# Four transfers of two blocks each, instead of one of eight, for the gate buffers of a hybrid decoder layer

### What is the reference?

```python
hn = rmsnorm(x, norm1_g)
xa, ga, q, k, v, r, gl, za, zb = split_in(hn @ w_in)
...
ya = jax.nn.gelu(ga, approximate=False) * ha            # Hawk branch
...
o = rmsnorm(o, gla_norm_g).astype(x.dtype).reshape(B, T, GLA_HEADS * GLA_DV)
yb = o * jax.nn.silu(r)                                 # GLA branch
m = jax.nn.sigmoid(za) * (ya @ w_pa) + jax.nn.sigmoid(zb) * (yb @ w_pb)
x = x + m @ w_out
x = x + peer(rmsnorm(x, norm2_g), peer_wq, peer_k1, peer_k2, peer_u, peer_v)
```

### What was edited?

Each of the three buffers is brought back by four transfers of two blocks, each with a semaphore of its own, and VectorE waits for the transfer that holds the block it needs next. The transfers of `zsb` are issued one by one behind the roundings of every second block of the GLA output, instead of all at once behind the last.

```diff
-    sig_stored, zsa_in, sr_in, zsb_in = (sem(n) for n in ("sig_stored", "zsa_in", "sr_in", "zsb_in"))
+    sig_stored = sem("sig_stored")
+    zsa_in, sr_in, zsb_in = ([sem(f"{n}{i}") for i in range(KT // 2)] for n in ("zsa_in", "sr_in", "zsb_in"))
@@ ScalarE
-            def from_dram(dst, first, done):
-                act.dma_start(dst[:, :, :], s_dram[first:first + KT, :, :].rearrange("k p t -> p k t")
-                              ).then_inc(done, 16)
+            def from_dram(dst, first, done, i):
+                act.dma_start(dst[:, 2 * i:2 * i + 2, :],
+                              s_dram[first + 2 * i:first + 2 * i + 2, :, :].rearrange("k p t -> p k t")
+                              ).then_inc(done[i], 16)
 
             act.wait_ge(tile_done, N_PA)
-            from_dram(zsa, 0, zsa_in)
+            for i in range(KT // 2):
+                from_dram(zsa, 0, zsa_in, i)
@@
-            from_dram(sr, KT, sr_in)
+            for i in range(KT // 2):
+                from_dram(sr, KT, sr_in, i)
@@
             for k in range(KT):
                 act.wait_ge(ya_done, KT + k + 1)
                 A(y2_hi[:, k, :], o[:, k, META:], ACT.Copy).then_inc(yhi_done, 1)
+                if k % 2:
+                    from_dram(zsb, 2 * KT, zsb_in, k // 2)
             act.wait_ge(small_out, 32)
-            act.wait_ge(ya_done, 2 * KT)
-            from_dram(zsb, 2 * KT, zsb_in)
@@ VectorE
-            dve.wait_ge(zsa_in, 16)
             for m in range(KT):
                 n = N_PA + m
+                dve.wait_ge(zsa_in[m // 2], 16)
@@
-                    dve.wait_ge(sr_in, 16)
+                    dve.wait_ge(sr_in[h], 16)
@@
-            dve.wait_ge(zsb_in, 16)
             for m in range(KT):
                 n = N_PB + m
+                dve.wait_ge(zsb_in[m // 2], 16)
```

### What does the profiler show before the change?

The page is one execution under the profiler, slowest core; times in us unless marked ns, Lnnn a source line. Parts: engine busy times, 40 slices in busy tenths (PEclk is TensorE's granted clock), DMA queues, the critical chain, the costliest instruction groups (busy, mean ns, idle before and its releaser), DMA issues.

```text
span 2267.9 us, 39562 instructions
## 1 busy us (share of the span) xinstructions
PE 2220.2 (98%) x14908; PEld 2152.9 (95%) x14908; DVE 1480.8 (65%) x3516; ACT 650.6 (29%) x815; POOL 1237.7 (55%) x929
## 2 busy tenths in 40 slices
PE   8999999999999999999999999999999999999997
PEld 7899999999999999999999999999999999999996
DVE  6431743686765476878888887421367787777777
ACT  3211423563111011223222232322333333333322
POOL 4444342354555456577787877772136565656551
PEclk9999999999999999999999999999999999999998
DMA  6345354647998756774444444444698989898973
GB/s 211 105 144 162 113 161 155 202 149 255 298 327 283 240 161 210 213 214 131 131 131 130 131 131 130 126 130 128 246 344 307 340 304 341 295 348 299 343 229 124
DMA packets 294803, 477.54 MB, mean 211 GB/s; under 512 B 32928, under 2 KB 206112, under 8 KB 292400
## 3 DMA queue, kind: packets, MB, share of 16 engines
q1 hardware_dynamic: 203008, 285.84, 39.8%
q10 hardware_dynamic: 54832, 123.04, 14.7%
q0 software_dynamic: 36864, 67.45, 8.9%
HBM read 394.59 MB, written 148.75 MB: 240 GB/s over the span
## 4 chain that ended last, share of the span: by engine, by line
PE 91%; DVE 5%; DMA 1%; ACT 1%; issue 1%; ACTq 0%; DVEq 0%; SPq 0%; POOL 0%; POOLq 0%
PE ps L523 59%; PE ps L781 26%; PE ps L625 1%; DMA sr<-sig_scratch 1%; PE ps L737 1%; PE ps L679 1%; PE ps L701 1%; DVE rstd L1489 0%; PE ps L691 0%; PE ps L652 0%; PE ps L562 0%; PE ps L586 0%; DVE h_lo L1196 0%; DVE attn L1294 0%; DVE zed L1283 0%
## 5 line engine op out<-in xcount | busy, mean ns | idle before, releaser
L1576 DVE TENSOR_TENSOR w_lo<-w_raw,w_hi 128x1024 fp32r<-128x1024 f32 x242 | 296.6, 1225 | 394.5 <-ACT w_hi L1063 393.8
L468 POOL DMA_INDIRECT gate_table<-g_sum,g_idx x384 | 417.7, 1088 | 151.7 <-issue 128.8
L1063 ACT ACTIVATE w_hi<-w_raw 128x1024 fp32r<-128x1024 f32 x242 | 256.5, 1060 | 816.1 <-PE ps L523 522.7
L523 PE MATMUL ps<-n_lo,w_hi 128*128 128x288 f32 x2048 | 438.5, 294 | 0.0
L523 PE MATMUL ps<-n_hi,w_lo 128*128 128x288 f32 x2048 | 435.9, 294 | 0.0
L523 PE MATMUL ps<-n_hi,w_hi 128*128 128x288 f32 x2048 | 435.1, 293 | 0.3 <-POOL w_lo L450 0.3
L447 POOL TENSOR_SCALAR w_hi<-w_raw 128x1024 fp32r<-128x1024 f32 x110 | 128.6, 1169 | 473.1 <-issue 353.3
L781 PE MATMUL ps<-c_hi,w_lo 128*128 128x448 f32 x1024 | 371.7, 363 | 0.0
L781 PE MATMUL ps<-c_lo,w_hi 128*128 128x448 f32 x1024 | 371.1, 362 | 0.0
L781 PE MATMUL ps<-c_hi,w_hi 128*128 128x448 f32 x1024 | 368.9, 360 | 1.0 <-issue 0.8
L523 PEld LDWEIGHTS ps<-n_hi,w_lo 128*128 128x128 f32 x2048 | 329.5, 187 | 0.0
(11 more groups left out here) (282 smaller groups left out, 3196.9 us busy)
## 6 DMA issues: line engine op xcount, KB each, us to landing
value_rows<-in_down SPq DMA_DIRECT2D x128, 512.0 KB
w_raw<-in_up SPq DMA_DIRECT2D x128, 512.0 KB
w_raw<-in_down SPq DMA_DIRECT2D x128, 512.0 KB
w_raw<-in_trunk SPq DMA_DIRECT2D x96, 512.0 KB
act_scratch<-ast ACTq DMA_DIRECT2D x128, 288.0 KB, 2.2
gate_table<-zeros SPq DMA_DIRECT2D x32, 896.0 KB, 8.2
c_act<-act_scratch ACTq DMA_DIRECT2D x16, 1792.0 KB, 17.0
c_gate<-gate_table ACTq DMA_DIRECT2D x16, 1792.0 KB, 22.2
```

The costliest lines, as they stand in the source:

```text
L468: nc.gpsimd.indirect_dma_start(g_cells, bass.IndirectOffsetOnAxis(ap=idx, axis=0), gate, None).then_inc(scattered, 16)
L523: last = nc.tensor.matmul(ps[:, 2 * p + a, 0:w], wt[:, k, :], act[:, k, t0 + a * w:t0 + (a + 1) * w], start=k == 0 and part == 0, stop=k = ...
L1063: A(w_hi[j % 2][:, :, :], w_raw[j][:, :, :], ACT.Copy).then_inc(d_hi_done, 1)
L1576: V.tensor_tensor(w_lo[j % 2][:, :, :], w_raw[j][:, :, :], f(w_hi[j % 2][:, :, :]), ALU.subtract).then_inc(d_lo_done, 1)
```

### How long did it take before?

| what | before |
|---|---|
| time, median of 3 (lowest to highest) | 2269.7 us (2269.32 to 2269.72) |
| the profiled execution: its time, its span | 2269.72 us, 2267.9 us |
| TensorE (PE) busy | 2220.2 us, 98% |
| VectorE (DVE) busy | 1480.8 us, 65% |
| ScalarE (ACT) busy | 650.6 us, 29% |
| GpSimd (POOL) busy | 1237.7 us, 55% |
| mean granted clock of TensorE | 0.991 |
| chain that ended last | PE 91%, DVE 5%, DMA 1%, ACT 1% |

### What happened to the run time?

New time over old: 0.9981, so close to no change.

| | before | after |
|---|---|---|
| median (lowest to highest) | 2269.51 us (2266.62 to 9551.56, 22 runs) | 2265.47 us (2261.02 to 2270.28, 22 runs) |
| ratio, 95% interval | | 0.9981 (0.9975 to 0.9987) |
| the profiled execution: its time, its span | 2269.72 us, 2267.9 us | 2267.99 us, 2266.2 us |
| TensorE busy, VectorE busy | 2220.2 us, 1480.8 us | 2221.2 us, 1478.9 us |

The 9551.56 us is one disturbed run, which the ratio leaves out. The median fell by 4.0 us (the ratio says 4.3, from 2.9 to 5.7). The part ahead of this stage, the same work in every version, ended between 527.7 and 532.0 us in the eleven traces of this document, so moments of two traces are compared here from one common event, the start of the last y_lo ahead of the stage (the last low part of the Hawk branch). It stands at 528.18 in the trace of before and at 530.21 in that of after.

What follows compares the result with a forecast made beforehand. TensorE was taken as the bound, so only its standstills and slow clock count: 5.0 us from product 7 starting earlier plus 2.9 us from the clock holding, sum 7.9, gave 2261.9 us, range 2259.8 to 2266.

Steps and rivals of the forecast that it cites:

- The pieces land in turn, the first near 535, and the 2.71 us go: First gate buffer: first piece there near 535, mix 0 runs before product 2 wants its PSUM pair; TensorE's 2.71 us wait goes.
- VectorE starts its first reciprocal 2.5 us earlier: VectorE's first reciprocal can start when ScalarE's root is done, 540.76, instead of behind mix 0 and 1 at 543.3.
- VectorE's second wait, 2.49 us, goes too: VectorE's wait for the whole second gate buffer, 2.49 us, disappears.
- Mix 5 ends 5.0 us earlier: VectorE's mix 5, for which product 7 waits, ends at 578.5; product 7 starts near 578.6, 5.0 us gained.
- 0.8 us of the wait are left, and the clock holds: 2.9 us more: TensorE's 3.07 us wait ahead of product 7 shrinks to 0.8, so the half clock behind it goes: 2.9 us more.
- The third buffer gives nothing, and issues may make it slower: Earlier third buffer gains nothing; nine extra issues and that buffer could delay weight loads or roundings: 2274 us; slower 0.03.
- a clock drop that stays: A more likely miss: the half clock behind the wait ahead of product 7 remains, 2265 us; no chance of its own given.

### Why the time fell by half of what was predicted

Predicted were 2261.9 us and a gain of 7.9; measured were 2265.47 us and 4.0. The main cause of the 4.0 us is that TensorE no longer waits for the first gate buffer ahead of product 2 (2.71 us before, none after). TensorE's and GpSimd's rhythm moves 2.7 us earlier with it, and VectorE's mix 5 by 2.95 us. In the traces, the main cause of what is missing is that VectorE fell into step behind `w_lo`, the low parts of the weight tiles that GpSimd makes, so that the wait ahead of product 7 stayed at 3.08 us. In the medians that wait is the smaller part: two versions whose traces have no wait there took 2264.09 and 2264.89 us, 1.4 and 0.6 us under the change.

Moments are counted here from the start of the last y_lo ahead of the stage, the last low part of the Hawk branch, since the part before it varies; the stretch runs from there to the end of product 7. It took 64.7 us before, and 60.7 us in both traces of the change.

- **The pieces land in turn, the first near 535, and the 2.71 us go.** Right, with a smaller margin. The first piece landed 7.0 us behind its issue (532.84 to 539.86), where 4.5 was forecast, still before TensorE wanted the pair back. With the first buffer in pieces alone, the ratio was 0.9991 (0.9982 to 1.0), and with the second alone 0.9986 (0.9977 to 0.9996), so in time the shares of the two buffers cannot be told apart.
- **VectorE starts its first reciprocal 2.5 us earlier.** This step failed. ScalarE does the root that the reciprocal needs, and ScalarE issues the transfers. Eight pieces and the 36 KB of hidden state held it until 543.43; counted from the last y_lo its table load came 7.8 us later than before, and the root 2.7 us later. The reciprocal started 15.3 and 14.2 us behind the last y_lo in two traces, 15.0 before. With three pieces and the hidden state issued behind the root it started at 12.6, and so it did with the hidden state alone moved.
- **VectorE's second wait, 2.49 us, goes too.** The wait went, but the scaling pair now stood beside GpSimd's w_lo and took 3.77 us; the second of its two instructions took 2.96 us, until just behind the end of w_lo, where it takes 0.82 alone. The Trainium skill, page "SBUF — State Buffer", section "SBUF: two separate sides", says that GpSimd and a VectorE instruction with two SBUF inputs need one shared port pair, that whoever starts first holds it for the whole instruction, and that the other is blocked. The scaling reads `o` and `rstd`, and this trace agrees, with 2.96 us against 0.82.
- **Mix 5 ends 5.0 us earlier.** This step failed too: it ended 2.95 us earlier. The sum took VectorE's own work as fixed and put GpSimd at nothing, although a gating pair that takes 1.43 us alone took 3.28 us beside w_lo in the trace of before. The same 2.95 came with the first buffer alone in pieces, although VectorE there waited for the whole second one as before: three traces with the reciprocal at 13.3, 14.2 and 15.3 us have mix 5 at 52.4. What binds them is w_lo, which TensorE's tiles release: it stretched a scaling pair to 2.5 us in the last cycle too. With GpSimd's four w_lo held until VectorE had gated each head, and nothing else changed, mix 5 came at 49.5, the wait ahead of product 7 fell to 0.19 us, and the kernel took 2262.15 us, ratio 0.9964 (0.9952 to 0.9976); the reciprocal came at 13.0 in its trace, so VectorE was less late there as well. With the same hold on the kernel before, mix 5 came 2.7 us earlier without any change of a transfer and with the reciprocal as late as before, but no gain in time could be told (0.9997, 0.9986 to 1.0008). What lets w_lo get in first in the change is that the root is late against TensorE's tiles, which come 2.7 us earlier. In the two traces of the change w_lo began 4.2 and 5.6 us behind the first reciprocal; it began 7.1 us behind it where VectorE stayed ahead, with the hidden state alone or three pieces with it issued behind the root, and mix 5 then came at 49.3, 6.0 us earlier than before and more than forecast.
- **0.8 us of the wait are left, and the clock holds: 2.9 us more.** The wait was 3.08 us and the granted clock fell again, to 0.71 in the 3.4 us behind it, between the levels of 1.2 and 2.4 GHz; product 7 took 8.3 us where 6.4 is usual and 9.3 were taken before. So 1.0 of the 2.9 us came back. The term was also too sure: with the first buffer alone in pieces an equal wait of 3.08 us was followed by a granted clock of 1.00, and product 7 took 6.7 us. The Trainium skill, page "TensorE: Matmul & The Clock Gate", part 1, section "What's actually happening", says that the watch on TensorE's activity runs freely and does not start with the kernel; by that, equal waits can end either way, and these two traces agree.
- **The third buffer gives nothing, and issues may make it slower.** In the traces of before and after, every VectorE instruction that reads the third buffer waited for TensorE and none for the transfer, so the third gave nothing. The issues did cost, at the root and not at the weight loads or the roundings that were named.

The measured 2265.47 us is also close to the 2265 that was named for a clock drop that stays, but not by its way: that had 5.0 us from mix 5 and nothing from the clock, and the traces have 2.95 and 1.0. That the two agree is luck, and 2265.47 lies near the slow end of the range of 2259.8 to 2266.

One piece stays open. With no wait at all, three pieces and the hidden state issued behind the root, the stretch was 8.6 us shorter than in the trace of before, while the median fell by 5.2 (2264.09 against 2269.25). About 1 us of the difference was lost behind product 7, where the rest of the execution took 1677.8 us instead of 1676.8. The rest is most likely that the 64.7 us of the traced execution are not what the kernel before always takes. An estimate from the traces: with the earliest last y_lo of all traces (527.7) and the shortest rest (1676.7), an execution with 64.7 us between them takes 2269.1 us or more, but 8 of the 22 runs of the kernel before took less. In the same way 60.7 us give at least 2265.1 us for the change, and 9 of its 22 runs took less, five of them 2261.0 to 2261.4. So the half clock, and in the change perhaps the place behind w_lo, seem to come in a part of the executions only. That is not shown, since the kernel before was traced once and the change twice, and none of the fast executions is among them.

### What carries over to other kernels?

Before splitting a transfer, look at what the engine that issues it does next: here nine issues, most of them made while earlier transfers were in flight, took 10.4 us of ScalarE in the trace of the change, and one small transfer moved behind the urgent operation gave that operation its place back. When a wait is removed, VectorE meets another phase of GpSimd's work, so read which of its operations would now run beside GpSimd's; the same instructions moved a point on the critical path by 3 us. A half clock behind a wait is worth its price only in the executions where it falls, so one trace prices it too high or too low.

### What did the runs show of the hardware?

- The issue of a transfer takes longer while earlier ones are in flight. The pieces of `sr` took 0.48 us for the first and 5.43 us for the other three while `zsa` was in flight, and 1.41 us for those three when they were issued later. The issue of the 36 KB hidden state took 2.31 and 2.04 us in the two traces of the change, 6.16 us with the first buffer alone in pieces, and 0.36 and 0.48 us behind the root. The bytes in flight do not settle it: behind two whole buffers the same issue took 2.01 us in the kernel before, and 3.39 us there with GpSimd held back.
- GpSimd's w_lo makes a VectorE scaling of 0.82 us last 2.96 us. Two different phases between the engines hold themselves over four heads: behind w_lo with scaling pairs of 2.3 to 3.8 us, or ahead of it with pairs of 1.55 us.
- Behind a TensorE wait of 3.08 us the granted clock was 0.71 in two traces and 1.00 in a third, and product 7 took 8.3 us and 6.7 us.
- The start of the last y_lo, ahead of which nothing was changed, lay between 527.7 and 532.0 us in eleven traces, so a difference of 4 us between two single executions says little about a change.
